# Three routing constants moved behind the expert buffers, and a 192-byte gap behind u

## The diff under test

Three constants (`tri_b`, `desc`, `ident_b`: 256, 128 and 64 bytes a partition) leave the block in front of `u_hi` and are allocated last. All that follows them starts 448 bytes lower. A gap of 192 bytes is put behind `u_lo`, and the gap ahead of `ring_gain` grows by 192 bytes. `ring_high` lies over `u_hi`.

Counted from the declarations, with each tile rounded up to 32 bytes, these are the distances from the start of `ring`, modulo 1024 bytes:

| tiles | before | after |
|---|---|---|
| u_hi, u_lo, ring_high | 704 | 256 |
| bufB, bufG, cpad, bufC, bufD, gateB, gateA, bufA | 704 | 448 |
| ring_gain, hn, ring_out, xslot, y_hi, y_lo, sel | 704 | 448 |
| ring, extra | 0 | 0 |

```diff
-GAP = 40
+MIXER_GAP = 48
+GAP = 40 + MIXER_GAP
...
         ident = sb("ident", [P, P])
         ones = sb("ones", [P, P])
-        tri_b = sb("tri_b", [P, P], BF16)
         ones_b = sb("ones_b", [P, P], BF16)
...
-        desc = sb("desc", [P, NE])
         slot_no = sb("slot_no", [P, 2])
-        ident_b = sb("ident_b", [NE, NE], BF16)
...
         u_hi = sb("u_hi", [P, KC, T], F32R, mixer_mem)
         u_lo = sb("u_lo", [P, KC, T], F32R, mixer_mem)
+        sb("mixer_gap", [P, MIXER_GAP], F32, mixer_mem)
         MIXER = [("bufB", 0, KC * T), ...
...
         rankT = sb("rankT", [NE, T], BF16, moe_mem)
+        tri_b = sb("tri_b", [P, P], BF16)
+        desc = sb("desc", [P, NE])
+        ident_b = sb("ident_b", [NE, NE], BF16)
```

## The computation

```python
def token_mixer(u, ...):
    z = u @ w_in
    u_rnn, u_gelu, c_val, c_gate, z_ga, z_gb = jnp.split(z, list(SPLITS), axis=-1)
    h = rg_lru(causal_depthwise_conv(u_rnn, rnn_conv_w, rnn_conv_b), ...)
    y_a = (h * jax.nn.gelu(u_gelu)) @ w_rnn_out
    c = c_val * jax.nn.sigmoid(c_gate)
    c = causal_depthwise_conv(c, conf_conv_w, conf_conv_b)      # 31 taps
    c = jax.nn.silu(layer_norm(c, conf_ln_g, conf_ln_b))
    y_b = c @ w_conf_out
    mixed = jax.nn.sigmoid(z_ga) * y_a + jax.nn.sigmoid(z_gb) * y_b
    return mixed @ w_out

h = x + token_mixer(rms_norm(x, g_mix), ...)
t = rms_norm(h, g_ffn)
for e in range(N_EXPERTS):
    hid = jax.nn.silu(t @ w_gate[e]) * (t @ w_up[e])
    out = out + combine[:, e:e + 1] * (hid @ w_down[e])
return rms_norm(h + out, g_final)
```

## Baseline

| | us |
|---|---|
| median of 3 runs | 443.56 (442.14 to 444.78) |
| profiled execution | 442.92, span 440.1 |
| TensorE (PE) busy | 416.6 (95%) |
| TensorE weight loads (PEld) busy | 341.2 (78%) |
| VectorE (DVE) busy | 236.5 (54%) |
| ScalarE (ACT) busy | 202.0 (46%) |
| GpSimd (POOL) busy | 156.4 (36%) |
| chain that ended last | PE 51%, DVE 35% (tap products 21%), DMA 4%, ACT 4% |
| DMA | 143.03 MB, mean 325 GB/s |

### One profiled run, no edit

The page is one execution under the profiler, slowest core; times in us unless marked ns, Lnnn a source line. Parts: engine busy times, 40 slices in busy tenths (PEclk is TensorE's granted clock), DMA queues, the critical chain, the costliest instruction groups (busy, mean ns, idle before and its releaser), DMA issues.

```text
span 440.1 us, 9389 instructions
## 1 busy us (share of the span) xinstructions
PE 416.6 (95%) x3722; PEld 341.2 (78%) x3722; DVE 236.5 (54%) x527; ACT 202.0 (46%) x344; POOL 156.4 (36%) x97
## 2 busy tenths in 40 slices
PE   8999999999999999999999899969789999999992
PEld 8899999998999999999987556634555575565751
DVE  2989999999999977985365121111102111211115
ACT  7774556849987499466152313210302033032123
POOL 4299998885999959007100000000000000000001
PEclk9999999999999999999999999998969999999998
DMA  8996888863676398979996999999999999999972
GB/s 294 295 288 221 293 292 290 294 239 97 149 233 201 113 373 287 333 243 363 407 375 234 420 418 421 418 414 417 421 421 418 422 414 421 422 419 420 413 288 97
DMA packets 58770, 143.03 MB, mean 325 GB/s; under 512 B 5044, under 2 KB 43964, under 8 KB 47976
## 3 DMA queue, kind: packets, MB, share of 16 engines
q1 hardware_dynamic: 58712, 142.44, 85.4%
q10 hardware_dynamic: 16, 0.00, 0.0%
HBM read 141.39 MB, written 1.05 MB: 324 GB/s over the span
## 4 chain that ended last, share of the span: by engine, by line
PE 51%; DVE 35%; DMA 4%; ACT 4%; SPq 2%; issue 2%; POOLq 0%; POOL 0%; ACTq 0%; DVEq 0%
DVE ps L1120 21%; PE ps L1767 14%; PE ps L1728 8%; PE ps L1827 6%; PE ps L1519 5%; PE ps L1520 5%; PE ps L1521 5%; DMA ring<-in_w_up 4%; PE ps L1700 3%; PE ps L1470 3%; DVE ps L1133 1%; ACT xslot L949 1%; SPq L537 1%; DVE cpad L1179 1%; DVE ps L1168 1%
## 5 line engine op out<-in xcount | busy, mean ns | idle before, releaser
L701 POOL TENSOR_TENSOR ring_r<-ring,ring_r 128x1024 fp32r<-128x1024 f32 x58 | 147.6, 2575 | 48.1 <-ACT ring_r L754 47.9
L1519 PE MATMUL ps<-u_hi,ring_r 128*128 128x256 f32 x368 | 102.2, 278 | 0.9 <-ACT bufC L842 0.5
L1520 PE MATMUL ps<-u_lo,ring_r 128*128 128x256 f32 x368 | 101.6, 276 | 0.0
L1521 PE MATMUL ps<-u_hi,ring_r 128*128 128x256 f32 x368 | 101.6, 276 | 0.0
L1120 DVE SCALAR_TENSOR_TENSOR ps<-cpad,par,ps 128x256 f32<-128x256 f32 x232 | 92.1, 482 | 1.1 <-ACT ps L787 1.1
L707 POOL TENSOR_TENSOR hres<-xslot,ring 128x512 f32<-128x512 f32 x1 | 1.3, 1269 | 223.7 <-ACT xslot L1008 223.7
L754 ACT ACTIVATE ring_r<-ring 128x2048 fp32r<-128x2048 f32 x34 | 65.3, 1920 | 11.3 <-DMA ring<-in_w_in 6.1
L1519 PEld LDWEIGHTS ps<-u_hi,ring_r 128*128 128x128 f32 x368 | 69.1, 188 | 1.7 <-ACT bufC L842 0.9
L1520 PEld LDWEIGHTS ps<-u_lo,ring_r 128*128 128x128 f32 x368 | 69.1, 188 | 0.0
L1521 PEld LDWEIGHTS ps<-u_hi,ring_r 128*128 128x128 f32 x368 | 69.1, 188 | 0.0
L1384 DVE SCALAR_TENSOR_TENSOR y_lo<-ps,wslot,y_hi 128x1024 fp32r<-128x1024 f32 x9 | 11.6, 1283 | 72.4 <-ACT y_hi L945 72.4
(11 more groups left out here) (285 smaller groups left out, 704.5 us busy)
## 6 DMA issues: line engine op xcount, KB each, us to landing
ring<-in_w_in SPq DMA_DIRECT2D x22, 1024.0 KB, 5.4
ring<-in_w_gate SPq DMA_DIRECT2D x16, 1024.0 KB, 12.3
ring_high<-in_w_gate SPq DMA_DIRECT2D x16, 1024.0 KB, 23.2
ring<-in_w_up SPq DMA_DIRECT2D x16, 1024.0 KB, 16.3
ring<-in_w_down SPq DMA_DIRECT2D x12, 1024.0 KB, 18.8
ring<-in_w_down SPq DMA_DIRECT2D x20, 512.0 KB, 13.1
extra<-in_w_up SPq DMA_DIRECT2D x8, 1024.0 KB, 25.7
ring<-in_w_rnn_out SPq DMA_DIRECT2D x4, 1024.0 KB, 5.0
```

The costliest lines, as they stand in the source:

```text
L701: gp.tensor_tensor(ring_r[:, MIX_SLOT + k % SEG, cols], ring[:, MIX_SLOT + k % SEG, cols], ring_r[:, HI_SLOT + k % SEG, cols].bitcast(F32) ...
L1519: pe.matmul(dst, w_hi(k), x_hi(k), start=(k == 0), stop=False)
L1520: pe.matmul(dst, w_hi(k), x_lo(k), start=False, stop=False)
L1521: last = pe.matmul(dst, w_lo(k), x_hi(k), start=False, stop=(k == KC - 1))
```

## Timing with the edit

Slower: a run takes 1.3% more time than it did.

The changed kernel took 450.03 us (median of 4 runs, 449.28 to 451.92) against 444.17 us (442.14 to 445.11). The ratio is 1.0126, with a 95% interval of 1.0092 to 1.0160: slower by 1.3%.

The account below looks back on a forecast made before the run. The prediction took VectorE to bound the kernel up to about 157 us, TensorE from 158 to 222 us, then transfers. Half of a 1.7 us TensorE gain, 0.8 us, gave 442.8 us, range 438.5 to 446.0.

Parts of the forecast that it names:

- The time can change only if the rate of some instruction depends on where its operands lie.: Whole kernel: the change only moves tiles and removes no instruction, byte or wait; no size given.
- Up to 157 us a faster TensorE is worth nothing: Mixer to about 157 us: the chain runs mostly through VectorE's tap products, busy 15.00 of 15 us; no gain.
- the 577 matmuls: Mixer, 158 to 222 us, TensorE always busy: 64 us / 111 ns = 577 matmuls, 3 ns each giving 1.7 us.
- The likeliest case: Mixer matmuls from 158 to 222 us: half the 1.7 us gain, 0.8 us, so 442.8 us.
- Two distances in the experts: Expert matmuls with ring and ring_high, 704 and 0 bytes off xslot: 380 and 379 ns, lowering the chance of a gain.
- The strongest way to end slower: Mixer's 577 matmuls: new distances 256 and 448 meet, 6 ns more each, 3.5 us, 447 us; slower by over 0.5%: 0.17.
- What TensorE finishes earlier frees memory earlier: From 158 us into the experts: DMA share 0.56 at 190 to 200 us, then 415 GB/s; the end follows transfers.
- TensorE waits 18.95 us: Expert stage near 302 us: claimed TensorE wait for an expert's weights, 18.95 us.

Follow-up runs that it names:

- the six other kernels: Follow-up kernels: constants moved, 445.22 us; all at 256, 452.18; gap alone, 448.72; everything moved by 576 bytes, 446.37; u alone at 256, 450.27; weights moved, 454.17.

## Review

### Why the prediction was wrong

The main cause of the loss: u came to lie 256 bytes (modulo 1024) off the weights instead of 704, and at that distance TensorE starts a 256-column matmul with new 128x128 weights every 120.0 ns instead of every 113.4 ns. u is streamed by 1104 matmuls, so this is 1104 x 6.5 ns = 7.2 us (6.5 ns before rounding); the mixer ended 7.15 us later, and the kernel took 450.03 us instead of 444.17. With only u at 256 and the other operands at their old distance it took 450.27 us, ratio 1.0113. With the weights moved towards an unmoved u it took 454.17 us, at the same 120.0 ns. With weights and operands moved together by 576 bytes, it took 446.37 us, and u's pace was 113.3 ns for all but its last 72 matmuls. With the three constants moved and nothing else it took 445.22 us, ratio 0.9997.

Step by step:

- "The time can change only if the rate of some instruction depends on where its operands lie." Right, and it does: the counts stayed, the mean granted clock was 0.984 and 0.986, TensorE's waits in the mixer shrank, and the pace of its matmuls changed.
- Up to 157 us a faster TensorE is worth nothing, so only the 577 matmuls from 158 to 222 us count. This step failed. It is an argument for a gain and was used for a loss as well. VectorE led the chain before 157 us, but TensorE was also busy for 15.00 of 15 us, so it had little in hand. When it slowed down it took the chain over: tap products from 21% of it to none of its main lines, TensorE from 51% to 85%. And the 577 hold none of u's matmuls, the last of which starts at 152 us in the kernel before. They are those of the other operands, and u's 1104, which carried the loss, were left out of the sum.
- The likeliest case is half a gain of 3 ns a matmul, 442.8 us. The sign was wrong. The 3 ns between the mixer's 111 ns and the experts' 108 ns were taken for a collision that the new distance might cure. No row showed that 704 was a bad distance, and the runs show it as the better of the two tried for u (113.4 against 120.0 ns); the other operands ran at 119.9 ns at 256 and at 118.7 ns at 896. And 111 and 112 ns were too low: they came from dividing a window by its count, which takes in matmuls that reach over the edges, while the starts give 113.4.
- Two distances in the experts (704 and 0 bytes) show one duration, which lowers the chance that distance matters. The rows were read rightly, the inference was weak: the experts' matmuls kept 380 and 379 ns through a second change of distance (to 448 and 192 bytes), while the mixer's changed. They load 32 columns of weights where the mixer loads 128. The prediction named this as a limit; that it is the reason is not shown.
- The strongest way to end slower: the new distances cost the 577 matmuls 6 ns each, 3.5 us, 447 us. The mechanism was this one, with a chance of only 0.17. That 6 ns comes near the 6.5 measured for u is luck, as no row gave it, and it stood on the wrong matmuls: the other operands' 576 became slower by 3.2 ns on average, 113.5 to 116.7. With u's 1104 the same working gives 443.56 + 6.6 = 450.2 us.
- What TensorE finishes earlier frees memory earlier, and the end follows the transfers. Right with the sign turned: the mixer ended 7.15 us later, the transfer of expert weights near 302 us started 6.9 us later, and the span ended 6.6 us later. But "TensorE waits 18.95 us" was misread: that is the length of the transfer, and TensorE waits 4.8 us for weights in `ring`.

The starts of the mixer's matmuls in the two timelines account for the 7.15 us. The steps between u's matmuls add up to 124.1 us before and 131.3 after (7.2 more), and those between the others' to 63.8 and 65.8 us (2.0 more). The breaks between them, in which TensorE waits or does other products, add up to 17.9 and 15.1 us (2.8 less), and the first of these matmuls starts at 15.90 and 16.55 us (0.65 later). The last is no effect of the distance: it lies between 15.77 and 17.02 us in the six other kernels, in no order of distance. So the breaks gave back 2.8 us of the delay. Part of that are waits for VectorE and ScalarE, such as these two of the kernel before, which the changed kernel does not have:

```profile
142.21 1.10 PE L1580 MATMUL ps<-lnw,ones 128*128 128x256 f32 x4 [0.42 <-ACT gateB L762]
...
158.43 1.13 PE L1580 MATMUL ps<-bufB,ones 128*128 128x256 f32 x4 [0.62 <-DVE bufB L1187]
```

The 2.0 us of the other operands can't be put down to their new distance of 448 bytes. They ran at 117.8 ns from 165 to 213 us, but kernels with those operands at the old 704 bytes ran them at 117.8 ns too, and took 65.8 to 66.0 us for the same steps.

### What to carry to other kernels

Where each matmul loads new 128x128 weights while it streams 256 columns, as here, the distance between the two tiles modulo 1024 bytes is a parameter of its own. Moving 448 bytes of constants, harmless in themselves, and adding a gap of 192 bytes cost 1.3% here; so a change that resizes any early tile should be followed by a look at the pace of matmul starts. When two engines are both busy with hardly a break, the one that is off the chain has hardly any slack for a loss (2.8 us of the mixer here), and a bound worked out for a gain doesn't hold for it. Read the pace from the starts in the timeline. A row's mean moved by the same 7 ns (276 to 283), but its level is far from the pace, because it overlaps its neighbours, and a window's count has an edge.

### What the runs showed of the hardware

- The pace of a 128x128 weight load with a 256-column matmul was about 113.4, 117.8, 118.7 or 120.0 ns at a granted clock of 1.00, and steady for one operand between two pauses of TensorE. In the changed kernel 87 matmuls fitted into 10 us with GpSimd busy all of it (170 to 180 us) and with GpSimd idle (190 to 200 us), so GpSimd doesn't set it.
- The nearest reading of these runs is that TensorE's two reads, of the weights and of the streamed operand, get in each other's way; no trace shows the collision itself. The Trainium skill, TensorE: Matmul & The Clock Gate, section "Step-by-step: what each phase is for", says that loading the next tile's weights "doesn't steal SBUF read bandwidth from the running matmul". This case speaks against it: with 256 instead of 704 bytes between the same two operands the same matmuls took 120.0 instead of 113.3 ns, and the measurement decides. The formula for the warm gap in the section "Back-to-back issue gap" of that page of the Trainium skill, columns / 2.4 + 2.5 ns, is given there for an isolated matmul, without the weight load; an estimate by it for 256 columns is 109 ns. The experts' matmuls with 32 columns of weights took 6.91/64 = 108 ns; the mixer's with 128 took 113.3 ns at best.
- At 704 bytes there are two paces, 113.4 and 117.8 ns, and one gives way to the other at a pause of TensorE, with the same operands on both sides of it. With 192 bytes of gap added and nothing else moved, u ran at 113.3 ns up to 98 us, at 117.8 ns from 106 to 143 us and at 113.3 ns from 146 us. The changed kernel's operands at 448 bytes showed both too, 113.4 ns up to 164 us and 117.8 ns from 165 us. In the four kernels with u at 256 bytes its matmuls ran at 120.0 ns from start to end. Why a pause decides, and whether this is behind the spread of the kernel before (442.17 to 449.92 us over 25 runs), stays open.
- How the pace depends on the distance between 0 and 1024 bytes was not mapped: 256, 448, 704 and 896 were seen, and with each the distance 512 bytes off it. So 256 and 768 gave one pace in the same kernel, and 704 and 192 gave another.
